# Recurrent weights in one transfer, x in four, and a later turn among the first key products

### What does this kernel compute?

```python
mod = jax.nn.silu(c) @ w_ada + b_ada
sh1, sc1, g1, sh2, sc2, g2 = [m[:, None, :] for m in jnp.split(mod, 6, axis=-1)]
h = x * (1 + sc1) + sh1
fq, fk, fv, fg, sq, sk, sv, xr, xg = jnp.split(h @ w_in, IN_SPLITS, axis=-1)
...
xc, conv_new = causal_dwconv(xr, conv_prev, w_conv, b_conv)
r = jax.nn.sigmoid((jnp.einsum('btni,nij->btnj', xb, w_r).reshape(B, T, D_LRU) + b_r).astype(jnp.float32))
i = jax.nn.sigmoid((jnp.einsum('btni,nij->btnj', xb, w_i).reshape(B, T, D_LRU) + b_i).astype(jnp.float32))
log_a = LRU_C * r * jax.nn.log_sigmoid(lam.astype(jnp.float32))
a = jnp.exp(log_a)
u = jnp.sqrt(-jnp.expm1(2.0 * log_a)) * i * xc.astype(jnp.float32)
```

### What does the change do?

The recurrent weights come in one transfer of 1 MB, behind the first x; x comes in four transfers of two tiles. TensorE's first products change their order: tile k + 1's product for the first half stands ahead of the adaLN product, and tile k's for the second half behind it. Among the keys, the last adaLN product moves behind the last gates, its turn behind the first part of M2, and the sample's key, its sums and the wide queries each one part of M2 later; VectorE and ScalarE follow (`take_mod` after `root_rows(1)`, `recur(1)` after the copy of the wide queries, `ada_copy` after the last gate rows).

```diff
-        x_full = [sem("x_full%d" % n) for n in range(KT)]
+        x_full = [sem("x_full%d" % n) for n in range(len(X_PIECES))]
...
             for q in range(4):
-                sp.dma_start(x_w[:, 2 * q:2 * q + 2], i["w_x"][:, q].rearrange("p (k n) -> p k n", k=2)).then_inc(x_weights[q], 16)
-                for n in (2 * q, 2 * q + 1):
-                    sp.dma_start(hT[:, n], i["x"][:, n]).then_inc(x_full[n], 16)
+                for n, piece in enumerate(X_PIECES):
+                    if piece[0] // 2 == q:
+                        tiles = slice(piece[0], piece[-1] + 1)
+                        sp.dma_start(hT[:, tiles], i["x"][:, tiles]).then_inc(x_full[n], 16)
+                if q == 0:
+                    sp.dma_start(x_w, i["w_x"].rearrange("p (k n) -> p k n", k=KT)).then_inc(x_weights, 16)
                 if q < 3:
                     ada_load(2 * q + 2)
                     ada_load(2 * q + 3)
...
             root_rows(0)
+            root_rows(1)
             take_mod(len(BATCHES) - 1)
-            root_rows(1)
             take_keys("M2", 0)
             recur(0)
...
-            recur(1)
-            dve.sem_inc(lru_done, 1)
             take_keys("M2", 2)
             dve.wait_ge(qb_mm, 1)
             v.tensor_copy(q_bc[:], ps[:, 6:8, 0:W]).then_inc(qb_out, 1)
+            recur(1)
+            dve.sem_inc(lru_done, 1)
...
             gate_rows("i", 0)
-            ada_copy(len(BATCHES) - 1)
             gate_rows("r", 1)
             keep_keys("M1", 2)
             gate_rows("i", 1)
+            ada_copy(len(BATCHES) - 1)
             decays(0)
...
                 recurrent_input(0, k)
-                recurrent_input(1, k)
                 if q == 3:
+                    recurrent_input(1, k)
                     recurrent_input(0, k + 1)
                     recurrent_input(1, k + 1)
                     continue
+                recurrent_input(0, k + 1)
                 ada(k + 2)
-                recurrent_input(0, k + 1)
+                recurrent_input(1, k)
                 ada_turn(k + 2)
...
             ada(NF + 2)
-            ada(NF + 3)
             gates("r", 1)
             k_product("M1", 2)
             gates("i", 1)
+            ada(NF + 3)
+            k_product("M2", 0)
             ada_turn(len(BATCHES) - 1)
-            k_product("M2", 0)
+            k_product("M2", 1)
             sample_k()
-            k_product("M2", 1)
+            k_product("M2", 2)
             key_sums()
-            k_product("M2", 2)
             queries_wide()
```

More of the change, by code:

```diff
@@ L239, in hybrid_core @@
         late_mm, late_out, late_tr, late_mod = [sem(n) for n in ("late_mm", "late_out", "late_tr", "late_mod")]
-        x_weights = [sem("x_weights%d" % n) for n in range(KT // 2)]
-        ada_mm, ada_out, ada_tr = [sem(n) for n in ("ada_mm", "ada_out", "ada_tr")]
+        x_weights, ada_mm, ada_out, ada_tr = [sem(n) for n in ("x_weights", "ada_mm", "ada_out", "ada_tr")]
         smp_mm, smp_out = sem("smp_mm"), sem("smp_out")
@@ L494, in _ @@
                 take_mod(2 * n + 1)
-                dve.wait_ge(x_full[2 * n], 16)
+                dve.wait_ge(x_full[n], 16)
                 k = piece[0]
@@ L1023, in _ @@
                 act.wait_ge(mod_ready, 2 * q + 2)
-                act.wait_ge(x_full[k], 16)
+                act.wait_ge(x_full[q], 16)
                 step(a.activation(x_own[:, k], hT[:, k, OWN:SMP + 1], ACT.Copy))
@@ L1276, in recurrent_input @@
             def recurrent_input(t, k, first=0, end=3):
-                pe.wait_ge(x_weights[k // 2], 16)
+                pe.wait_ge(x_weights, 16)
                 pe.wait_ge(h_dve, k // 2 + 1)
@@ L1712, in build_program @@
         i[name] = [arg(name + kind, [pool_rows // NPG, NPG * W]) for kind in ("_fox", "_sb")]
-    i["w_x"] = arg("w_x", [P, KT // 2, 2 * UC])
+    i["w_x"] = arg("w_x", [P, KT * UC])
     for name in ("ada", "k", "q", "g", "v", "out", "up", "down"):
@@ L1771 @@
         "cache_v_fox": a["cache_fox_v"][0].reshape(-1, NPG * W), "cache_v_sb": a["cache_sb_v"][0].reshape(-1, NPG * W),
-        "w_ada": units(a["w_ada"][0], UC), "w_x": units(xr, UC)[0].reshape(P, KT // 2, 2 * UC), "w_g": units(xg, UC),
+        "w_ada": units(a["w_ada"][0], UC), "w_x": units(xr, UC)[0], "w_g": units(xg, UC),
         "w_k0": k_fox[:, :VK * W], "w_k1": k_sb[:, :VK * W], "w_k2": k_sb[:, VK * W:], "w_k3": k_fox[:, VK * W:], "w_q": units(np.concatenate([fq, sq], 1), UC),
```

### What does the profiler show before the change?

The page is one execution under the profiler, slowest core; times in us unless marked ns, Lnnn a source line. Parts: engine busy times, 40 slices in busy tenths (PEclk is TensorE's granted clock), DMA queues, the critical chain, the costliest instruction groups (busy, mean ns, idle before and its releaser), DMA issues.

```text
span 494.5 us, 7759 instructions; the slowest of 8 cores (485.2 to 494.5 us)
## 1 busy us (share of the span) xinstructions
PE 455.0 (92%) x3209; PEld 333.6 (67%) x3209; DVE 239.3 (48%) x561; ACT 134.5 (27%) x327; POOL 22.5 (5%) x15
## 2 busy tenths in 40 slices
PE   2598899879999999999997899999999999999993
PEld 1355586434444445655565777776989999999993
DVE  1111179549998131534325788784379223222235
ACT  1122275273010212100142655553042111111123
POOL 1000000100381000000000000000000000000000
PEclk9999999998999999999998999999999999999998
DMA  7999999360023730022019555540558888888821
GB/s 184 277 272 305 319 324 315 136 254 0 1 70 103 276 96 0 2 85 85 1 30 304 210 167 174 165 159 23 190 194 297 276 307 282 302 292 298 290 91 43
DMA packets 14290, 88.99 MB, mean 180 GB/s; under 512 B 1776, under 2 KB 2432, under 8 KB 5424
## 3 DMA queue, kind: packets, MB, share of 16 engines
q1 hardware_dynamic: 13392, 81.34, 50.2%
q0 software_dynamic: 864, 7.17, 4.0%
HBM read 87.12 MB, written 1.38 MB: 179 GB/s over the span
## 4 chain that ended last, share of the span: by engine, by line
PE 77%; DMA 14%; DVE 4%; ACT 2%; SPq 2%; issue 1%; DVEq 0%
PE ps L1677 16%; PE ps L1519 15%; PE ps L1365 13%; PE ps L1689 8%; DMA ada_ring<-in_w_ada 8%; DMA area_h<-in_x 3%; PE ps L1653 3%; DMA gate_w<-in_gate_w 3%; PE ps L1545 3%; PE ps L1596 2%; PE ps L1570 2%; PE ps L1478 2%; PE ps L1549 2%; PE ps L1283 1%; PE ps L1335 1%
## 5 line engine op out<-in xcount | busy, mean ns | idle before, releaser
L1677 PE MATMUL ps<-area_k,ring 128*128 128x131 f32 (+1 forms) x640 | 73.4, 275 | 0.0
L1677 PEld LDWEIGHTS ps<-area_k,ring 128*128 128x128 f32 x640 | 72.6, 191 | 0.0
L1365 PE MATMUL ps<-area_h,ring 128*128 128x512 f32 x96 | 43.0, 597 | 1.0 <-ACT area_p L1059 1.0
L1689 PE MATMUL ps<-area_h,ring 128*128 128x129 f32 x352 | 40.9, 275 | 0.0
L958 DVE TENSOR_SCALAR area_p<-area_v,vec 128x131 f32<-128x131 f32 x22 | 6.4, 289 | 70.6 <-ACT area_v L1226 70.5
L1283 PE MATMUL ps<-area_h,area_k 128*128 128x342 f32 x96 | 33.8, 497 | 7.2 <-DVE area_h L499 7.2
L1689 PEld LDWEIGHTS ps<-area_h,ring 128*128 128x128 f32 x352 | 40.1, 192 | 0.0
L1365 PEld LDWEIGHTS ps<-area_h,ring 128*128 128x128 f32 x96 | 17.7, 189 | 23.0 <-issue 22.7
L1519 PE MATMUL ps<-ring,area_h 128*128 128x390 f32 x96 | 32.9, 494 | 0.0
L1283 PEld LDWEIGHTS ps<-area_h,area_k 128*128 128x128 f32 x96 | 18.7, 206 | 19.5 <-issue 13.6
L1224 ACT ACTIVATE area_v<-ps,vec 128x2 f32<-128x2 f32 x20 | 5.2, 262 | 87.6 <-PE ps L1677 87.6
(11 more groups left out here) (303 smaller groups left out, 703.8 us busy)
## 6 DMA issues: line engine op xcount, KB each, us to landing
ring<-in_w_up SPq DMA_DIRECT2D x22, 1024.0 KB, 5.8
ada_ring<-in_w_ada SPq DMA_DIRECT2D x12, 1024.0 KB, 14.8
area_h<-in_w_ada SPq DMA_DIRECT2D x12, 1024.0 KB, 5.6
ring<-in_w_down SPq DMA_DIRECT2D x11, 1024.0 KB, 5.5
area_h<-in_x SPq DMA_DIRECT2D x8, 513.0 KB, 16.3
ring<-in_w_out SPq DMA_DIRECT2D x4, 1024.0 KB, 5.9
ring<-in_w_q SPq DMA_DIRECT2D x3, 1024.0 KB, 23.1
ring<-in_w_k SPq DMA_DIRECT2D x4, 768.0 KB, 13.5
```

The lines of the kernel that those rows point to most:

```text
L1365: last = mm(ps[:, b + f, 0:HK - 1], weights[:, k, f * P:f * P + P], tokens[:, k, 0:HK - 1], start=k == 0 and product in ("M1", "M2", "M7") ...
L1677: last = mm(ps[:, 3 + p % 4, at:at + n], w[:, k, j * P:j * P + P], (hc if p < EARLY else h2)[:, k, first:first + n], start=k == 0, stop=k ...
L1689: last = mm(ps[:, m // 3, m % 3 * NY:m % 3 * NY + NY], w[:, k, m * P:m * P + P], gated[:, p], start=p == 0 and m % 3 == 0, stop=p == FT - ...
```

### How fast was the old version?

| | before |
|---|---|
| time, median of 3 runs (lowest to highest) | 491.8 us (491.51 to 492.15) |
| the profiled execution: its time, its span | 496.33 us, 494.5 us |
| spans of the 8 cores | 485.2 to 494.5 us |
| TensorE busy | 455.0 us, 92% of the span |
| VectorE, ScalarE, GpSimd busy | 239.3, 134.5, 22.5 us |
| chain that ended last | TensorE 77%, DMA 14%, VectorE 4%, ScalarE 2%, SyncE's queue 2% |
| in it, adaLN weights, x, gate weights | 8%, 3%, 3% |

### What was predicted before the run?

Transfers were taken to bound the kernel up to the gates, VectorE's chain to end the key stage; +0.3 us at the x tiles and -1.2 us among the keys gave -0.9 us, with shorter idle times 490.7 us, range 489.0 to 493.0.

### What happened to the run time?

The edit cost 6.2% of the run time.

The change made the kernel slower: 522.26 us (521.6 to 522.82) against 491.98 us (491.51 to 492.52), ratio 1.0621 with a 95% interval of 1.0603 to 1.0640. The forecast was 490.7 us, so it failed in direction and in size.

The account below looks back on a forecast made before the run.

Parts of the forecast that it names:

- The forecast's sum: Whole kernel: +0.3 us at the x tiles, -1.2 us among the keys, a little more from shorter idle times; 490.7 us.
- The strongest way to slower: Longer rows move no faster, 2.3 us paid at the last x tile, 1.2 us back: 492.9 us; slower overall 0.21.
- the longer rows: Loads from the first product to the last x tile: 3.5 us if all gained the higher rate; 2 us taken.
- two tiles that land together: x tiles 6 and 7, 2.3 us apart before, both come at the later time; net of faster rows 0.3 us lost.
- the later arrival of the recurrent weights: First recurrent product, later by 0.75 MB of weights, lies under the transfers, so no cost was counted.
- the turn's product would wait for nothing: Among the keys, its 1.26 us wait for weights goes behind the last gates; decays start some 1.3 us earlier.
- the forecast 1.2 us: Key stage: with the decays earlier, all of VectorE's chain and the stage's end come about 1.2 us earlier.
- VectorE as the limit: Key stage: VectorE's chain sets the end; the sample key's sum came 0.3 us before the wide queries.

### Why was the prediction wrong?

**The main cause of the measured outcome is TensorE's granted clock, which the change brought from 1.00 to 0.81 on most cores for some 160 us.** In the profiled execution the six slow cores had 0.82 from 126 to 178 us and 0.80 to 0.81 from there to 288, which is 31 us of lost work, and spans of 518 to 520 us; the two cores that kept 1.00 had 486 and 489 us. TensorE was busy without a break from 126 to 178 us on either kind of core; the same products only took longer.

**The step that failed is the one that was not taken.** The forecast's sum, a gain of 1.1 us, went by product times at full clock and counted shorter idle times of TensorE as a pure gain. The strongest way to slower that it named was rows that move no faster, 492.9 us; the clock stood in neither, and it cost some 30 us.

**The last x tiles.** The forecast gave the longer rows 2 us, set against them 2.3 us for two tiles that land together, and put the later arrival of the recurrent weights at nothing: the first recurrent product was to lie under the transfers. The rate rose about as forecast, from 306 to 324 GB/s in the mean of the eight cores (33 to 45 us), and the last tiles were there before their scale and shift, so the 2.3 us did not come. But the term put at nothing was not nothing: the first product waited 2.8 to 4.8 us for the recurrent weights and started at 19.4 us in the mean instead of 18.5; from there TensorE waited for no transfer and took 41.8 us instead of 43.4. The recurrent input ended at 61.1 us in the mean instead of 61.9; in the later traces it was 61.7 to 62.2 us with the new transfers, 61.0 and 61.5 with the old, so no gain is shown. The forecast had read this stage from the slowest core of its execution, which ended at 65.9 us; that core's lateness is what went away (the latest core after: 62.5 us).

**The key products.** That the turn's product would wait for nothing was right. From the end of the recurrent input to M6 the slowest core took 119.61 - 60.55 = 59.1 us after, against 126.17 - 65.92 = 60.3 us before: the forecast 1.2 us, but partly by luck. The sample key's sum came 2.5 us sooner behind the recurrent input (55.8 instead of 58.4 us), and 1.3 us of that were lost again, since TensorE now waits 2.86 us ahead of the wide queries for VectorE and runs them at half clock. It starts M6 at half clock too, and the rest went there: the last key product ended 111.4 us behind the recurrent input before (mean of eight cores), and 111.4 and 111.6 us in the two traced executions of the change in which no core fell. The forecast had seen VectorE as the limit, not what the wait does to the clock. So in runs in which no pair fell the whole change gains next to nothing: 492.92 and 494.25 us on one chip against a median of 493.66 for the kernel before, and, fed with zeros for x and the adaLN weights, a ratio of 0.9993 (0.9971 to 1.0015). No run of the whole change shows the forecast gain of 1.1 us.

**What in the change brings the clock down.** A pair of neighbouring cores (0 and 1, 2 and 3, and so on) counts here as fallen when both had a mean clock of 0.95 or less. Shown: it is the change and not the chip alone, since beside it on one chip 4 of 16 pairs fell with the change (two runs of four) and none of 52 without (thirteen runs), on another 5 of 20 (three of five) against 3 of 60 (three of fifteen). Shown: one pause among the first key products keeps it away. With one added wait of 4 us ahead of M2, everything else as in the change, none of 44 pairs fell in eleven runs, where 5 of 20 fell without the wait on that chip, and the time was 495.71 us, ratio 1.0004 (0.9971 to 1.0036) to the kernel before. How the pause does it is not shown: it brings idle time, half a clock behind it, and a shorter wait ahead of the wide queries, and in its trace no two cores of a pair reached M2's last part less than 0.78 us apart.

Not needed and not enough by itself: the drop to half clock directly ahead of the long dense products and the climb inside them. Put into the kernel before, a wait of 4.3 us ahead of the wide queries felled 2 of 12 pairs (of that kernel without the wait 8 of 28 fell on this chip), and with the change's own wait there filled by unused products 10 of 24 pairs fell, in the trace ahead of the filled wait. In the profiled execution of the change, though, the six cores fell at 127 us, after this climb and just after GpSimd's products had begun; that these had a part in those falls is not excluded. Neither part alone is shown to do it: the new transfers alone felled 1 of 16 pairs, the key order alone 2 of 8, on a chip that let the kernel before fall on 8 of 28; with both, and only the wide queries moved, 8 of 16 fell there, some in every run. That suggests that the key order counts where the transfers are new; what it does with the old transfers, in two runs, is not settled.

**What is suggested, not shown.** Cores that run in step may fall more easily. In five traces with the change's order up to 112 us and real data, five of the six pairs whose two cores started M2's last part within 0.41 us of each other, each counted from its own first instruction, fell there, and none of the fourteen pairs further apart did (three of these, all in the profiled execution that the result shows, fell later, at 127 us). That would fit the two parts working together, the transfers bringing the cores into step and the key order taking the idle time away. But the five come from two executions, nothing set the distance of two cores on purpose, and two equally close pairs did not fall: one with the key order of before (0.30 us) and one fed with zeros (0.41 us). Nor do the traces show that two cores start together: the time stamps of the first instructions of cores 4 and 5 in that execution lie 3.9 ms apart.

**What stays open.** Whether it is the current that the data draw: zeros lowered the count from 4 of 16 pairs to 2 of 40, which is few runs, with zeros in one operand only. Why the comparison that gave 522.26 us felled 19 of 20 pairs where two later chips felled a quarter. And what brings the clock down in the longest executions: in that of 575.09 us, with the change, two cores had a mean of 0.813 and 0.812 over the whole span, which a level of 0.81 gives only if it begins long before the key products, and the kernel before has a long one too (562.61 us, three pairs at 0.83 to 0.89).

### What carries over to other kernels?

A sum of product times holds only while the granted clock does, and here the clock cost 30 us where the sum moved by 1: before taking idle time out of a stage that all cores run together, ask what the clock will grant, and look at the clock of every core first when a small change moves the time by per cents. If pairs of cores fall to 0.81, count them over several executions on one chip, beside the kernel before, rather than comparing one profile with another. A pause of 4 us in the right place cost nothing measurable against the kernel before, and the runs of the change that fell took about 25 us or more above it. Read a stage from all cores before pricing it: the slowest core of an execution may be late for a reason that the next execution does not have.

### What did the runs show of the hardware?

- Besides its full and its half level, TensorE's granted clock has a third, 0.81, which it held in the traces from about 112 us, or from 127 us, until 270 to 290 us; from 300 to 480 us TensorE was busy 176 of 180 us on the fallen core 5 at 1.00.
- The cores fall by pairs, 0 with 1, 2 with 3, 4 with 5, 6 with 7: in the traces the two fall within 0.3 us of each other.
- Three chips let the same kernel before fall on 8 of 28, 0 of 52 and 3 of 60 pairs.
- With x in rows of 8,208 B and recurrent weights in rows of 8,192 B the loads from 33 to 45 us moved at 324 GB/s in the mean of eight cores (304 to 344), where rows of 4,104 and 2,048 B had 306 (298 to 318); the order of the loads differs too.
